# NSA value sums with the values stationary on column halves, and probability rows scaled before they are transposed

### What is the reference?

```python
p_cmp = jax.nn.softmax(s, axis=-1) * ok
o_cmp = jnp.einsum('bhgqn,bnhd->bqhgd', p_cmp.astype(v_cmp.dtype), v_cmp)
imp = jnp.einsum('bhgqn,ns->bhqs', p_cmp, overlap)
...
p = jax.nn.softmax(s, axis=(-2, -1))
o_sel = jnp.einsum('bhgqkl,bhqkld->bqhgd', p.astype(v_sel.dtype), v_sel)
...
p = jax.nn.softmax(s, axis=-1)
o_win = jnp.einsum('bhgqk,bkhd->bqhgd', p.astype(vb.dtype), vb)
g = lax.dynamic_slice_in_dim(gates, t0, Q_BLOCK, axis=1)
o = g[..., 0:1] * o_cmp + g[..., 1:2] * o_sel + g[..., 2:3] * o_win
```

### What was edited?

The value product takes the values as the stationary operand (64 columns) and the transposed probabilities as the moving one. Two heads go to the two column halves of the array, so that the result comes out transposed, and the transposes of the output fall away. Since gate and sum of a row can't be applied to a transposed result per row, the exponential accumulates its sum, and VectorE multiplies each row by gate over sum before it is transposed. The compressed branch is gated in the same way. The probabilities and the transposed pieces each have four slots, one per piece. In PLAN the transposes come 5 pieces behind the scores instead of 3 and stand behind the fills; the value products come 6 pieces behind instead of 4, and only at pieces of odd heads, for both heads of the pair. Waits elsewhere that named the old semaphores name the new ones.

```diff
@@ -254,7 +254,11 @@
         NB = NH * N_CMP
         pcmp = arena2[:, 0:4 * NB].rearrange("p (n h c) -> p n h c", n=4, h=NH)
         pcT = [arena2[:, 1024:1536], arena2[:, 1536:2048]]
-        prow = [arena2[:, 1024 * i:1024 * i + 1024] for i in range(2)]
+
+        def prow(i, n):
+
+            return arena2[:, HALF * (i % 4):HALF * (i % 4) + n * P]
+
         pT = [a3(3072 + 512 * i, 512) for i in range(2)]
         php = a3(3200, 264).rearrange("p (n c) -> p n c", n=4)
         imp = a3(3464, 128).rearrange("p (n c) -> p n c", n=4)
@@ -263,9 +267,22 @@
         score = small[:, 164:308].rearrange("p (n c) -> p n c", n=4)
         repl = small[:, 308:452].rearrange("p (n c) -> p n c", n=4)
         neg_max, part_max = small[:, 452:460], small[:, 460:464]
-        cmax, csum, rden, coef = small[:, 468:484], small[:, 484:500], small[:, 500:504], small[:, 504:508]
+        cmax, csum = small[:, 468:484], small[:, 484:500]
+        den, rden, coef = small[:, 484:492], small[:, 492:496], small[:, 496:500]
         kcn, kcsq = a3(3656, HD)[0:N_CMP], a3(3720, HD)[0:N_CMP]
-        oacc = mixT[:, :, :].rearrange("p c l -> p (c l)").rearrange("p (n x) -> p n x", n=TB)
+        out_bank = [3, 7]
+
+        def pT_slot(s, nb):
+
+            if s < 2:
+                return a3(3072 + 512 * s, nb * P)
+            c0 = 128 * (s - 2)
+            return kv_tok[:, 0:2 * nb, c0:c0 + HD]
+
+        def pT_block(s, i):
+
+            return pT_slot(s, 4)[:, i * P:(i + 1) * P] if s < 2 else pT_slot(s, 4)[:, 2 * i:2 * i + 2, :]
+
         th_s5, th_nsa = merged[:, 7, :], kvcT
 
 
@@ -323,7 +340,13 @@
                     ROWS.append((n, br, h, len(PIECES) - 1))
         NPC = len(PIECES)
         ROW_END = {end: row for row, (n, br, h, end) in enumerate(ROWS)}
-        V_END = {end: (n, br) for n, br, h, end in ROWS if h == NH - 1}
+        PARTNER = {(ROWS[row][:3], kb): i for i, (row, kb, nb, off) in enumerate(PIECES)}
+        PV_OPS = [i for i, (row, *rest) in enumerate(PIECES) if ROWS[row][2] % 2]
+        PV_EVEN = {i: PARTNER[ROWS[PIECES[i][0]][:2] + (ROWS[PIECES[i][0]][2] - 1,), PIECES[i][1]] for i in PV_OPS}
+        PV_COUNT = {}
+        for count, i in enumerate(PV_OPS):
+            PV_COUNT[i] = PV_COUNT[PV_EVEN[i]] = count + 1
+        N_END = {end: n for n, br, h, end in ROWS if h == NH - 1 and br == "sel"}
 
 
         FILLS = 100
@@ -350,22 +373,23 @@
         PLAN += fills[48:54] + [("mk", 1)]
         PLAN += fills[54:58]
         rest = fills[58:]
-        LAG_EXP, LAG_T, LAG_PV, LAG_OUT = 1, 3, 4, 5
+        LAG_EXP, LAG_SCALE, LAG_T, LAG_PV, LAG_OUT = 1, 3, 5, 6, 7
         for i in range(NPC + LAG_OUT + 1):
             if i < NPC:
                 PLAN.append(("sc", i))
             if i - LAG_EXP in ROW_END:
                 PLAN.append(("exp", ROW_END[i - LAG_EXP]))
-            if 0 <= i - LAG_T < NPC:
-                PLAN.append(("tp", i - LAG_T))
-            if 0 <= i - LAG_PV < NPC:
+            if i - LAG_SCALE in ROW_END:
+                PLAN.append(("scale", ROW_END[i - LAG_SCALE]))
+            if i - LAG_PV in PV_EVEN:
                 PLAN.append(("pv", i - LAG_PV))
-            if i - LAG_OUT in V_END and V_END[i - LAG_OUT][1] == "sel":
-                PLAN.append(("o", V_END[i - LAG_OUT][0]))
+            if i - LAG_OUT in N_END:
+                PLAN.append(("o", N_END[i - LAG_OUT]))
             take = round(len(rest) / (NPC - i)) if i < NPC else 0
             PLAN += rest[:take]
             rest = rest[take:]
-        T_ITEMS = [op for op in PLAN if op[0] in ("tp", "o")]
+            if 0 <= i - LAG_T < NPC:
+                PLAN.append(("tp", i - LAG_T))
 
         def n_bank(g):
 
...
@@ -1098,9 +1110,9 @@
                     else:
                         eng.wait_ge(S("br_read"), 16)
                     for h in range(NH):
-                        c0 = h * HD
-                        ins = mm(ps[:, 3, c0:c0 + HD], pcT[n % 2][0:N_CMP, h * P:(h + 1) * P],
-                                 vcmp[0:N_CMP, 0:HD], start=True, stop=True, skip_group_check=True)
+                        r = slice(HD * (h % 2), HD * (h % 2) + HD)
+                        ins = mm(ps[r, 3, h // 2 * P:(h // 2 + 1) * P], vcmp[0:N_CMP, 0:HD],
+                                 pcT[n % 2][0:N_CMP, h * P:(h + 1) * P], start=True, stop=True, skip_group_check=True)
                     ins.then_inc(S("pvc_done"), 1)
                 elif kind == "mk":
                     i = 4 + 5 * n
@@ -1133,35 +1145,33 @@
                     ins.then_inc(S("sc_fill"), 1)
                 elif kind == "tp":
                     row, kb, nb, off = PIECES[n]
-                    eng.wait_ge(S("p_exp"), n + 1)
-                    t_bank_free(op)
+                    eng.wait_ge(S("p_scaled"), row + 1)
+                    if n:
+                        eng.wait_ge(S("pT_read"), n)
+                    else:
+                        eng.wait_ge(S("th_done"), 16)
                     for i in range(nb):
                         ins = eng.transpose(ps[:, 1, i * P:(i + 1) * P],
-                                            prow[row % 2][:, (off + i) * P:(off + i + 1) * P], ident[:, :])
+                                            prow(n, 4)[:, i * P:(i + 1) * P], ident[:, :])
                     ins.then_inc(S("pT_ps"), 1)
                 elif kind == "pv":
                     row, kb, nb, off = PIECES[n]
                     m, br, h = ROWS[row][:3]
-                    v = 2 * m + (br == "sel")
                     eng.wait_ge(S("pT_read"), n + 1)
-                    if h == 0 and off == 0:
-                        if v >= 2:
-                            eng.wait_ge(S("on_read"), v - 1)
+                    if br == "win" and h == 1 and off == 0:
+                        if m >= 2:
+                            eng.wait_ge(S("on_read"), m - 1)
                         else:
                             eng.wait_ge(S("cmp_out"), TB)
                             eng.wait_ge(S("cs_read"), 4)
-                    vc = 64 if br == "sel" else 191
+                    vc = 64 if br == "sel" else 192
                     for i in range(nb):
-                        ins = mm(ps[:, 7 if v % 2 else 3, h * 65:(h + 1) * 65], pT[n % 2][:, i * P:(i + 1) * P],
-                                 kv_tok[:, kb + i, vc:vc + 65], start=h == 0 and off == 0 and i == 0,
-                                 stop=kb + i == m, skip_group_check=True)
+                        for e, piece in enumerate((PV_EVEN[n], n)):
+                            ins = mm(ps[HD * e:HD * e + HD, out_bank[m % 2], h // 2 * P:(h // 2 + 1) * P],
+                                     kv_tok[:, kb + i, vc:vc + HD], pT_block(piece % 4, i),
+                                     start=br == "win" and h == 1 and off == 0 and i == 0,
+                                     stop=br == "sel" and kb + i == m, skip_group_check=True)
                     ins.then_inc(S("pv_nsa"), 1)
-                elif kind == "o":
-                    eng.wait_ge(S("on_read"), 2 * n + 2)
-                    t_bank_free(op)
-                    for c in range(2):
-                        ins = eng.transpose(ps[:, 1, c * P:(c + 1) * P], oacc[:, n, c * P:(c + 1) * P], ident[:, :])
-                    ins.then_inc(S("o_ps"), 1)
 
             for q in range(16, 24):
                 for piece in range(3):
...
@@ -1420,22 +1430,27 @@
                 elif kind == "exp":
                     end = ROWS[n][3]
                     eng.wait_ge(S("max_ready"), n + 1)
-                    if n >= 2:
-                        eng.wait_ge(S("pT_ps"), ROWS[n - 2][3] + 1)
+                    if end >= 4:
+                        eng.wait_ge(S("pT_ps"), end - 3)
                     else:
                         eng.wait_ge(S("pvc_done"), TB)
                         eng.wait_ge(S("mk_fill"), 2)
                     for i in range(NPC):
                         row, kb, nb, off = PIECES[i]
+                        d = 2 * (n % 4) + off // 4
                         if row == n:
-                            eng.activation(prow[n % 2][:, off * P:(off + nb) * P], ps[:, 4 + i % 3, 0:nb * P], ACT.Exp,
-                                           bias=neg_max[:, n % 8:n % 8 + 1]).then_inc(S("p_exp"), 1)
+                            eng.activation(prow(i, nb), ps[:, 4 + i % 3, 0:nb * P], ACT.Exp,
+                                           bias=neg_max[:, n % 8:n % 8 + 1], accum_out=den[:, d:d + 1]
+                                           ).then_inc(S("p_exp"), 1)
                 elif kind == "tp":
                     eng.wait_ge(S("pT_ps"), n + 1)
-                    if n >= 2:
-                        eng.wait_ge(S("pv_nsa"), n - 1)
-                    w = PIECES[n][2] * P
-                    eng.activation(pT[n % 2][:, 0:w], ps[:, 1, 0:w], ACT.Copy).then_inc(S("pT_read"), 1)
+                    if n >= 4:
+                        eng.wait_ge(S("pv_nsa"), PV_COUNT[n - 4])
+                    nb = PIECES[n][2]
```

(92 more changed lines are left out.)

### What does the profiler show before the change?

One profiled execution on the slowest core, in us unless ns is written; L12 is line 12 of the kernel. 1 busy time (PEld: TensorE's weight loads), 2 busy tenths in 40 slices (PEclk: granted clock), 3 DMA queues, 4 the chain that ended last, 5 costly groups with the idle time before them and its releaser, 6 DMA issues.

```text
span 1481.5 us, 18380 instructions
## 1 busy us (share of the span) xinstructions
PE 1416.6 (96%) x7437; PEld 1158.4 (78%) x7437; DVE 680.3 (46%) x1053; ACT 354.0 (24%) x621; POOL 473.1 (32%) x240
## 2 busy tenths in 40 slices
PE   5997799999999899999999999999999999999998
PEld 4886467799887767777788888788888888888887
DVE  5898665535452553444345331533222232464641
ACT  5311544400101133444411010421111111232110
POOL 4333002234723110111034433234343343444542
PEclk9998899999988899999999999999999999999999
DMA  7420101032101010000011141411111111141122
GB/s 182 45 52 19 43 1 29 15 77 54 37 19 52 1 36 1 19 18 19 1 36 54 36 163 43 156 44 43 57 42 56 44 43 56 42 168 46 43 74 97
DMA packets 126821, 76.44 MB, mean 52 GB/s; under 512 B 39312, under 2 KB 113424, under 8 KB 126736
## 3 DMA queue, kind: packets, MB, share of 16 engines
q1 hardware_dynamic: 126752, 75.46, 18.2%
HBM read 66.93 MB, written 8.52 MB: 51 GB/s over the span
## 4 chain that ended last, share of the span: by engine, by line
PE 86%; DVE 9%; ACT 3%; issue 1%; DMA 0%; SPq 0%; ACTq 0%; DVEq 0%
PE ps L642 23%; PE ps L643 22%; PE ps L644 22%; PE ps L1125 4%; PE ps L1155 3%; PE ps L1139 2%; PE ps L877 1%; PE ps L894 1%; PE ps L907 1%; PE ps L657 1%; PE ps L1083 1%; DVE merged L1708 1%; DVE arena L1523 1%; PE ps L1102 1%; PE ps L851 1%
## 5 line engine op out<-in xcount | busy, mean ns | idle before, releaser
L554 POOL TENSOR_TENSOR wh<-raw,zero 128x1024 fp32r<-128x1024 f32 (+2 forms) x93 | 189.0, 2032 | 975.7 <-PE ps L644 957.8
L642 PE MATMUL ps<-hTh,wh 128*128 128x512 f32 x1008 | 404.2, 401 | 3.9 <-ACT arena L1346 3.1
L643 PE MATMUL ps<-hTl,wh 128*128 128x512 f32 x1008 | 397.3, 394 | 0.0
L644 PE MATMUL ps<-hTh,wl 128*128 128x512 f32 x1008 | 397.1, 394 | 0.0
L557 POOL TENSOR_TENSOR wl<-raw,wh 128x1024 fp32r<-128x1024 f32 (+2 forms) x93 | 257.9, 2773 | 7.3
L642 PEld LDWEIGHTS ps<-hTh,wh 128*128 128x128 f32 x1008 | 192.7, 191 | 44.0 <-ACT arena L1346 3.5
L644 PEld LDWEIGHTS ps<-hTh,wl 128*128 128x128 f32 x1008 | 192.2, 191 | 41.2
L643 PEld LDWEIGHTS ps<-hTl,wh 128*128 128x128 f32 x1008 | 192.6, 191 | 38.0
L644 PE MATMUL ps<-wh,hTl 128*128 128x512 f32 (+2 forms) x512 | 179.1, 350 | 0.0
L642 PE MATMUL ps<-wh,hTh 128*128 128x512 f32 (+2 forms) x512 | 179.0, 350 | 0.0
L643 PE MATMUL ps<-wl,hTh 128*128 128x512 f32 (+2 forms) x512 | 179.0, 350 | 0.0
(11 more groups left out here) (331 smaller groups left out, 1598.9 us busy)
## 6 DMA issues: line engine op xcount, KB each, us to landing
raw<-in_w_in SPq DMA_DIRECT2D x35, 512.0 KB, 3.9
raw<-in_w_up SPq DMA_DIRECT2D x32, 512.0 KB, 4.1
raw<-in_w_down SPq DMA_DIRECT2D x16, 512.0 KB, 3.7
merged<-in_x SPq DMA_DIRECT2D x8, 512.0 KB, 7.3
raw<-in_w_out SPq DMA_DIRECT2D x8, 512.0 KB, 3.7
merged<-in_x SPq DMA_DIRECT2D x2, 2048.0 KB, 10.1
x_keep<-merged SPq DMA_DIRECT2D x2, 2048.0 KB, 10.4
conv<-x_keep SPq DMA_DIRECT2D x1, 2048.0 KB, 8.3
```

The lines of the kernel that those rows point to most:

```text
L554: eng.tensor_tensor(wh[:, p, 0:n], raw[:, p, 0:n], zero1[:, 0:1].broadcast_to((P, n)), ALU.add).then_inc(s_hi[0], 1)
L642: mm(out_, ah, bh, start=first, stop=False, skip_group_check=True)
L643: mm(out_, ah, bl, start=False, stop=False, skip_group_check=True)
L644: return mm(out_, al, bh, start=False, stop=last, skip_group_check=True)
```

### What were the times without the change?

| what | us |
|---|---|
| time, median of 3 (1480.95 to 1482.01) | 1481.87 |
| the profiled execution, its own time | 1483.24 |
| the profiled execution, its span | 1481.5 |
| TensorE matmul busy in the span (96%) | 1416.6 |
| VectorE busy in the span (46%) | 680.3 |
| ScalarE busy in the span (24%) | 354.0 |
| span of the NSA pieces, the stretch from 527 to 746 us | 219 |
| TensorE busy in the parts of that stretch (69.39 + 57.71 + 39.67 + 45.46) | 212.2 |
| VectorE busy there (33.05 + 28.11 + 18.68 + 17.67) | 97.5 |
| ScalarE busy there (30.54 + 23.85 + 17.68 + 18.79) | 90.9 |

### What happened to the run time?

Change in run time: +2.9%.

The changed kernel takes 1524.82 us (median, 1523.92 to 1525.41) against 1481.94 us: 2.9% slower, ratio 1.0288 (95% interval 1.0272 to 1.0303). The span of the profiled execution went from 1481.5 to 1522.9 us, +41.4 us.

A forecast was written before the change was run, and what follows sets the result against it. The prediction took TensorE to bound the NSA pieces, busy 212 of 219 us. From 1482 us it took off 37 for cheaper products and output transposes and added 52 for new waits: 1497 us, range 1472 to 1516.

The forecast's parts named there:

- The scores' wait for the exponential: NSA pieces: TensorE waits about 1.0 us for an exponential it has only just released, in 32 rows, +32 us.
- The value products' wait for the copy: NSA pieces: one piece of scores doesn't cover exponential and copy in turn; 0.4 us on each of 48 products, +20 us.
- -37 us: NSA pieces: 528 value-product records at 0.070 instead of 0.132 us save 33 us, output transposes and their wait 4 more.
- the 4 us for the output transposes: NSA pieces: dropping the output transposes and the 2.6 us wait on their copy saves 4 us.
- +52 us: NSA pieces: the new order adds TensorE waits, 32 us at the scores and 20 us at the value products.
- VectorE's scaling has slack and stays hidden: NSA pieces: VectorE's scaling of the rows has slack of two pieces, so it stays hidden; no time was added for it.

### Why was the prediction right on the direction and wrong on the size?

The prediction was 1497 us, with a range of 1472 to 1516: slower, by a saving of 37 us and new waits of 52. The kernel took 1524.8 us, 43 us more than before and outside the range.

**The main cause of the slowdown** is the order of the work around a ring of four slots. Iteration i of PLAN starts with the scores of piece i and then has the later steps of earlier pieces. The exponential of the row that ends in piece i-1 needs the slot of piece i-5, and the transposes that free it stand at the very end of iteration i. For the next scores TensorE then needs the bank that the first exponential of this row reads. So it stops for about 0.92 us in each of the 32 rows of two pieces (29.3 us idle), and the copy behind the exponentials holds up value products (12.1 us) and transposes (9.5 us). With the transposes one piece earlier, and the scaling too, so that it is done by then, these waits fell from 53.2 to 9.4 us of idle time, and the same work on the same four slots took 1465.5 us instead of 1524.8. With the scaling alone earlier it took 1527.5 us, with the transposes alone earlier 1546.6 us.

The code makes this wait stricter than the slots ask for. ScalarE waits once ahead of both exponentials of a row of two pieces, for the slot of the second; the slot of the first was freed one iteration earlier, and it is the first that empties the bank the scores need. A wait of its own for each exponential might remove the scores' wait with the order left as it is. No run tried it.

**The scores' wait for the exponential: right in kind and nearly in size.** It was put at 1.0 us in 32 rows, 32 us with the tail of the last transpose. The trace has 32 waits with 29.3 us of idle time; with 0.2 us of uncovered tail each, which was the prediction's estimate, it is 36 us. What the prediction left out is the 0.19 us read of the accumulator, of which about 0.1 us stands in the wait; without the sums the wait was 26.0 us and the kernel 7.4 us faster.

**The value products' wait for the copy: right in kind, put too large.** It was put at 0.4 us on each of 48, 20 us. The idle time is 12.1 us at 23 of them, and with the products one piece later the kernel took 12.7 us less.

**"-37 us" for the cheaper products: too large.** This is one of the two terms that were mis-sized. It priced an old record at 0.132 us and a new one at 0.070, busy time over count. But the busy time of a group holds the tails of its last matmuls, which the following work covers. From the start of the products to the start of the next instruction, a piece of four blocks took 0.84 us in nearly all cases in the kernel before (736.04 to 736.88 us in its timeline); a pair of such pieces in the new form takes 1.03 us (694.12 to 695.15) instead of 1.68. A pair of two blocks saves much less (0.59 us for twice 0.37), a pair of one block nothing (0.37 us for twice 0.15). Summed like this, the old products took about 53 us and the new ones 36, so it was the price of the old form that was wrong: 0.10 us a record and not 0.132. The saving is an estimate of some 17 us where 33 were forecast, and about 21 where 37 were, with the 4 us for the output transposes, which no run measured by itself. The kernel with scaling and transposes both earlier points the same way: in its NSA pieces TensorE was busy 202.6 us against 214.6 before, only 12 us less.

**"+52 us" for the new waits: too small.** This is the other. Taking 21 us from the 222 of before, the pieces would last about 201 us; they last 270, so the waits and what hangs on them cost some 69. Of these about 48 us are more idle time (45.8, and the 2.6 us of a wait that went with the output transposes). The transposes' waits, 9.5 us for the copy of the piece before them and 2.3 us for the scaling, 20 in number, were put at nothing: there is one bank for transposes, and each set waits until ScalarE has emptied it, now behind one or two exponentials. That the idle time, 53.2 us, comes out near the forecast 52 is luck: these waits make up for the smaller wait of the value products. The rest, about 21 us, is tails of matmuls that nothing covers any more, and a lower clock (0.97 over 270 us, at most some 8 us). How those 21 us divide was not measured.

The two misses, 16 us of saving and 17 us of waits, go the same way and lead from the 1497 us forecast to 1530. Outside the pieces the changed kernel is 6.6 us faster, which was not forecast, and that leads to about 1523. As the 69 us are taken from the measured stretch, this is bookkeeping and confirms nothing. The direction was right for the reason given, while both sizes behind it were off.

**"VectorE's scaling has slack and stays hidden": right for this order and no more.** TensorE waits 2.3 us for it. But with the transposes alone one piece earlier it was 62.2 us. Transposes 5 pieces behind the scores thus paid for the place of the scaling, and they can go back to 4 only with the scaling 2 pieces behind.

### What carries over to other kernels?

A lag in a software pipeline has two ends. A later step gives its inputs more time and keeps the buffers that it reads longer, so write down for each ring who frees a slot in which iteration, and who asks for it; if the freeing step is at the end of the very iteration that asks, the in-order engine pays the whole round trip. Where one step sits between two neighbours, move the steps together: here each of two moves alone brought nothing or a loss, and both brought 4%. To size the saving of a cheaper matmul, take the time from its start to the start of what follows, not its group's busy time.

### What did the runs show of the hardware that was not expected?

Where TensorE waits often, its granted clock is lower too. In the kernel before, idle 7.4 of 222 us in the pieces, it was 1.00; in the changed one, idle 53.2 of 270 us, 0.97; with the transposes alone earlier, idle 64.3 of 298 us, 0.88; with scaling and transposes both earlier, idle 9.4 of 212 us, 0.99. No run varied the waits and nothing else, so that the waits lower the clock is argued from these four. In the changed kernel's timeline, behind a wait of 1.13 us and others before it:

```profile
592.64 0.22 PE L1143 MATMUL ps<-diag_mask,ident 128*128 128x128 bf16 x1
594.00 1.50 PE L1170 MATMUL ps<-arena 128*64 128x128 f32 x16 [1.13 <-ACT arena L1453]
...
596.45 0.63 PE L666 MATMUL ps<-hTh,wl 128*128 128x512 f32 x1
...
680.56 0.39 PE L666 MATMUL ps<-hTh,wl 128*128 128x512 f32 x1
...
694.12 1.09 PE L1170 MATMUL ps<-arena 128*64 128x128 f32 x16
```

The same matmul of 512 columns takes 0.63 us behind the wait and 0.39 elsewhere, the same sixteen records 1.50 us and 1.09. The slow ones are at the lower of the clock's two levels, 1.2 GHz: the granted clock from 590 to 600 us is 0.83. The Trainium skill, TensorE: Matmul & The Clock Gate, Part 1: The HAM clock gate, names these two levels and says that it is activity that releases the throttle; the trace agrees in so far as the slow matmuls stand behind a run of waits. The longest of these waits from 580 to 595 us is the 1.13 us shown.

An exponential that also sums is two instructions on ScalarE: the read of the accumulator took 0.19 us, beginning about 0.1 us before the end of the exponential as recorded, so that it adds some 0.1 us to each. Without the sums ScalarE was busy 92.0 us from 521 to 791 us instead of 100.5, which is 0.09 us for each of 96.
